# RWKV scan inverse: the power W also kept folded to 32 columns, spread by ScalarE

## The chip, the cores and the metric

The kernel runs on one core of a Trainium2 chip. The metric is the time of one execution on the device in microseconds, as the median of several runs.

## The reference

The network has two blocks; the change lies in the second layer of the second block, in its RWKV mixer. For each of 16 heads of width 64 and in both directions of time (z), a state S of 64 x 64 is carried over 768 positions: 256 of context and then 512 of the sequence.

```python
def _wkv_step(S, inp):
    r_t, w_t, k_t, v_t, a_t, b_t = inp
    sa = jnp.einsum('zbhvk,zbhk->zbhv', S, a_t)
    S = S * w_t[..., None, :] + sa[..., :, None] * b_t[..., None, :] + v_t[..., :, None] * k_t[..., None, :]
    return S, jnp.einsum('zbhvk,zbhk->zbhv', S, r_t)
```

Here w is the decay, k the modified key, a = -kk the negated unit key and b = kk times the learned rate. Because sa depends on the state that earlier positions left, a chunk of positions can be done at once only after a triangular system has been solved.

## The kernel before

`rwkv_scan` (from line 3538) cuts the 768 positions into 12 chunks (STEPS) of 64 (CH). Partitions 0 to 63 hold the forward direction, 64 to 127 the backward one, so that every small product is issued twice, on two quarters of the array (`mmul`). For each head three kinds of work are done, and written out in one order for each engine:

- the factors (`factor_part`): exponentials of the summed decays, the scaled keys and rates, made for the next head (`ahead`) while this head is inverted. On ScalarE they are five operations over 768 columns, in slots 0 to 4; for head 0 they run ahead of everything.
- the inverse: for each chunk, I minus a strictly triangular 64 x 64 matrix is inverted. `UNITS` lists 30 units. There are seven stages (PRODUCTS), and each has three groups (NG) of four chunks; n counts the 21 pairs of stage and group. Stage 0 (FIRST) joins blocks of two, and stages 1 to 3 square the power W and multiply the running inverse with it; W and the inverse are block diagonal with blocks of 32 there. Stage 4 (LAST_POWER) does the last multiplication, 5 (OUTER) and 6 (FINAL) join the two blocks of 32. Stages 1 to 3 are split into two units of two chunks each, the others take one unit a group.
- the walk: the state goes through the 12 chunks of the head before (`walk`). A step has three parts: `walk_state` on TensorE, then `walk_x` on ScalarE (line 3781, a copy of 64 columns); `walk_solve`, then `walk_sa` (line 3785, a scaled copy); `walk_share`, then `walk_sm` (line 3790). `WALK_PARTS` deals 26 of these parts out over the units, one behind each unit or none. Head 0 has no walk beside it, and the last head's walk follows the scan.

In a squaring (n of stage 1 to 3) the stationary operand of TensorE is Z, W turned, and the moving one is the row WR of a chunk: 64 columns of W, and 32 columns with the running inverse folded, its two blocks of 32 side by side, since the rest is zero. So a product of 96 columns gives the next power and what is added to the inverse. At the unit that ends a group ScalarE copies the power from the bank to WR (`copy_power`, line 3852). VectorE, which waits for that copy, adds the folded part (line 3962) and turns the power into Z (line 3949, called from `turn_product`) for the group's next stage, three products later.

The order on each engine is this. TensorE, for unit k: the product, then the walk part k - 1, then the squares' product of the next head (line 4031 by way of `mmul`, in slot 5). ScalarE, for unit k: the power copy if the unit ends a group, then the copy of walk part k - 1, then in every second unit a factor slot. VectorE, in units that end a group: the add and the turn of the group before, then a piece of the factors. GpSimd makes masked copies at a head's start and spreads the folded inverse over both blocks before stage 5 (line 3760). Semaphores connect them: `inv_ready` (product done), `z_copied` (copy done), `r_added`, `t_made` (turned).

SyncE loads the tables `masks`, `join` and `eye` at the scan's start (line 3699); `join[:, 3]` holds a 1 in each row and column of the same block of 32. GpSimd waits for all three before its first operation, `km` (line 3726), and `kh` (line 3731) follows. TensorE issues `keep_clock` products (line 93, 13 ahead of head 0's squares and 16 behind them, two records each).

## Time and profile before

| | |
|---|---|
| median of 3 runs | 4006.78 us |
| the runs | 4006.78, 4009.26, 3999.78 us |
| the profiled execution | 4001.04 us |
| its span | 3999.2 us, 76514 instructions |
| TensorE matmul busy | 3689.2 us, 92% |
| TensorE weight load busy | 2635.5 us, 66% |
| VectorE busy | 2316.2 us, 58% |
| ScalarE busy | 1210.3 us, 30% |
| GpSimd busy | 1289.5 us, 32% |

The shares are means over the whole network; the scan of the change fills about 560 us of it. A view of busy time by stretch, and the timeline of one engine, show what limits the scan itself. In a timeline a row has the start, the duration, the engine, the line, the operation, the tiles written and read, the shape and the count of merged instructions; the bracket gives the engine's idle time ahead of it and what ended it. A matmul of 32-bit numbers shows as two records. scan_WR, scan_Z and so on are the tiles of the scan, walk_memory those that the walk still needs when the scan is over, head_memory the inputs of a head.

### The profile page before, as it was taken

To read this page: it belongs to the slowest core of one execution; us is meant where nothing else is said; L and a number is where in the kernel's file an instruction comes from. 1 tells how busy PE (TensorE), PEld (TensorE's weight loads), DVE (VectorE), ACT (ScalarE), POOL (GpSimd) and SP (SyncE) were. 2 spreads that over 40 slices of the span, in tenths; PEclk is the share of its full clock that TensorE was granted. 3 is DMA by queue.
4 is the path that set the end of the run, shared out by engine and by line. 5 is a ranking of instruction groups with operands and counts; after the bars stand their busy time and mean duration, and the time that the engine had idled before them with its cause. 6 is when DMAs were issued, how large, how long until landed. Compare 5 with 4: busy or idle time off the path is not lost. (4 is left out here: it accounts for less than half of the span.)

```text
span 3999.2 us, 76514 instructions
## 1 busy us (share of the span) xinstructions
PE 3689.2 (92%) x30402; PEld 2635.5 (66%) x30402; DVE 2316.2 (58%) x3880; ACT 1210.3 (30%) x2668; POOL 1289.5 (32%) x1004
## 2 busy tenths in 40 slices
PE   8888999898999999899999998898999999899887
PEld 6667778757787798778344444783899997633332
DVE  4568982545986345566344444767777775533333
ACT  3352222344222322332111111224455554111112
POOL 4453445434445355474000000340555552000000
PEclk9999999998999999999999999999999998899999
DMA  4214543302554132234999997255433334599997
GB/s 129 57 54 168 186 155 100 105 1 89 174 182 160 61 106 76 87 131 183 407 420 420 420 420 308 84 186 200 125 91 92 88 96 148 218 376 421 421 421 307
DMA packets 231184, 787.42 MB, mean 197 GB/s; under 512 B 56008, under 2 KB 64024, under 8 KB 171136
## 3 DMA queue, kind: packets, MB, share of 16 engines
q1 hardware_dynamic: 225008, 764.05, 51.4%
q0 software_dynamic: 5328, 19.40, 1.2%
q8 instruction: 200, 3.28, 0.3%
q14 instruction: 72, 0.59, 0.0%
q10 hardware_dynamic: 576, 0.09, 0.0%
HBM read 736.08 MB, written 47.38 MB: 196 GB/s over the span
## 5 line engine op out<-in xcount | busy, mean ns | idle before, releaser
L3011 ACT ACT_TABLE_LOAD x32 | 41.1, 1283 | 519.6 <-PE moe1e_p_u L2957 262.7
L2887 POOL DMA_INDIRECT moe0e_xg<-moe_h,moe_first_rows x20 | 18.9, 947 | 541.1 <-DVE moe_first_rows L3044 535.4
L1227 DVE SCALAR_TENSOR_TENSOR f0u_ada<-hT,condition,f0u_ada 128x512 f32<-128x512 f32 x168 | 189.0, 1195 | 0.4 <-DVE f0u_ada L1227 0.4
L373 POOL TENSOR_TENSOR gmi_w_lo<-gmi_rows_w,gmi_w_hi 128x512 fp32r<-128x512 f32 x64 | 120.2, 1879 | 159.5 <-ACT gmi_w_hi L415 159.5
L1227 DVE SCALAR_TENSOR_TENSOR f1u_ada<-hT,condition,f1u_ada 128x512 f32<-128x512 f32 x168 | 157.8, 1007 | 13.4 <-DMA hT<-in_ada_w_dram 12.9
L4031 PE MATMUL scan_bank<-scan_WR,scan_Z 64*64 64x96 f32 (+1 forms) x3072 | 162.3, 237 | 3.1 <-DVE scan_Z L3949 3.0
L373 POOL TENSOR_TENSOR p_w_lo<-p_rows_w,p_w_hi 128x512 fp32r<-128x512 f32 (+3 forms) x88 | 113.1, 1286 | 160.7 <-ACT p_w_hi L415 160.7
L2887 POOL DMA_INDIRECT moe1e_xg<-moe_h,moe_first_rows x17 | 16.0, 940 | 453.1 <-DVE moe_first_rows L3044 447.4
L1159 POOL TENSOR_TENSOR f0u_w_lo<-f0u_w,f0u_w_hi 128x1024 fp32r<-128x1024 f32 x42 | 114.8, 2754 | 138.0 <-ACT f0u_w_hi L1175 138.0
L1159 POOL TENSOR_TENSOR f1u_w_lo<-f1u_w,f1u_w_hi 128x1024 fp32r<-128x1024 f32 x42 | 113.7, 2726 | 139.1 <-ACT f1u_w_hi L1175 139.1
L2984 PE MATMUL moe0e_p_y<-moe_ring,moe0e_gatedT 128*64 128x512 f32 x608 | 134.7, 594 | 7.8 <-ACT moe0e_gatedT L3013 7.8
L373 POOL TENSOR_TENSOR rp_w_lo<-rp_rows_w,rp_w_hi 128x512 fp32r<-128x512 f32 x48 | 79.9, 1665 | 166.2 <-ACT rp_w_hi L415 166.2
L4031 PEld LDWEIGHTS scan_bank<-scan_WR,scan_Z 64*64 64x64 f32 x3072 | 129.8, 134 | 4.6 <-DVE scan_Z L3949 4.3
L2984 PE MATMUL moe1e_p_y<-moe_ring,moe1e_gatedT 128*64 128x512 f32 x512 | 115.1, 602 | 10.8 <-DVE x L3040 9.4
L2957 PE MATMUL moe0e_p_g<-gm_uT,moe0e_xT 128*64 128x512 f32 x444 | 118.1, 600 | 1.6 <-ACT moe0e_xT L3005 0.8
L4031 PE MATMUL scan_bank<-walk_memory 64*64 64x64 f32 x1708 | 113.4, 223 | 4.7 <-ACT walk_memory L3790 2.2
L2957 PE MATMUL moe0e_p_u<-gm_uT,moe0e_xT 128*64 128x512 f32 x444 | 116.2, 592 | 0.0
L440 DVE CAST gmi_x_hi<-hT 128x768 fp32r<-128x768 f32 x64 | 42.9, 670 | 125.0 <-PE gmi_bank L362 124.7
L2984 PEld LDWEIGHTS moe0e_p_y<-moe_ring,moe0e_gatedT 128*64 128x64 f32 x608 | 49.5, 137 | 84.3 <-issue 68.9
L415 ACT ACTIVATE gmi_w_hi<-gmi_rows_w 128x512 fp32r<-128x512 f32 x64 | 40.4, 632 | 195.8 <-PE gmi_bank L362 194.0
L2177 POOL TENSOR_TENSOR gmo_w_lo<-gmo_w,gmo_w_hi 128x512 fp32r<-128x512 f32 x64 | 96.6, 1527 | 9.2 <-ACT gmo_w_hi L2313 9.2
L440 DVE CAST p_x_hi<-hT 128x512 fp32r<-128x512 f32 x88 | 40.6, 461 | 99.0 <-PE p_bank L362 98.4
(912 smaller groups left out, 11363.7 us busy)
## 6 DMA issues: line engine op xcount, KB each, us to landing
moe_ring<-in_moe_w_down_dram SPq DMA_DIRECT2D x140, 1024.0 KB, 18.3
gm_uT<-in_moe_w_gu_dram SPq DMA_DIRECT2D x111, 1024.0 KB, 18.0
moe_ring<-in_moe_w_gu_dram SPq DMA_DIRECT2D x102, 1024.0 KB, 21.8
walk_memory<-in_moe_w_gu_dram SPq DMA_DIRECT2D x60, 1024.0 KB, 24.5
hT<-in_ada_w_dram SPq DMA_DIRECT2D x48, 1024.0 KB, 6.8
f0u_w<-in_ffn_w_gate_up_dram SPq DMA_DIRECT2D x22, 1024.0 KB, 4.9
f1u_w<-in_ffn_w_gate_up_dram SPq DMA_DIRECT2D x22, 1024.0 KB, 4.9
gmi_rows_w<-in_ga_w_in_dram SPq DMA_DIRECT2D x64, 256.0 KB, 2.6
```

The costliest lines, as they stand in the source:

```text
L373: nc.gpsimd.tensor_tensor(w_lo[t % 2][:, 0:width], w[t % RAW][:, 0:width], w_hi[t % 2][:, 0:width], ALU.subtract).then_inc(w_lo_made, 1)
L415: nc.scalar.activation(w_hi[t % 2][:, 0:width], w[t % RAW][:, 0:width], ACT.Copy).then_inc(w_hi_made, 1)
L440: nc.vector.tensor_copy(x_hi[t % 2][:, tok], hT[:, k, tok]).then_inc(x_hi_made, 1)
L1159: nc.gpsimd.tensor_tensor(w_lo[u][:, g], w[:, g], w_hi[u][:, g], ALU.subtract).then_inc(lo_made, 1)
L1227: ins = V.scalar_tensor_tensor(out=acc[:, z, :], in0=src, scalar=cond[:, n * HALF + k, z:z + 1], in1=acc[:, z, :], op0=ALU.mult, op1=ALU.add)
L2177: nc.gpsimd.tensor_tensor(w_lo[s % RING][:, half[h]], raw[(2 * s + h) % RAW][:], w_hi[s % RING][:, half[h]], ALU.subtract).then_inc(w_lo_m ...
L2887: pool.indirect_dma_start(xg[:], None, H.h, bass.IndirectOffsetOnAxis(rows[:, 0:1], 0)).then_inc(gathered, 16)
L2957: mm = nc.tensor.matmul(p[r, :], xT[:, kd, r], weights(s, half, second)[:, k, g * HID:(g + 1) * HID], start=(kd == 0), stop=(kd == KD - 1) ...
L2984: mm = nc.tensor.matmul(p_y[n][r, :], aT[:, kh, r], ring[s, half][:, k, n * BANK:(n + 1) * BANK], start=(kh == 0), stop=(kh == KH - 1), sk ...
L3011: nc.scalar.activation(sg[:], p_g[:], ACT.Silu).then_inc(silu_ready, 1)
L4031: mm = nc.tensor.matmul(out[r], lhsT[r], rhs[r], start=start, stop=stop, skip_group_check=True)
```

## The change

The power W is also kept folded: its two blocks of 32 side by side in 32 columns. WR is now 64 columns wide, 32 with W and 32 with the running inverse. Stages 1 to 3 stream 64 columns for each chunk instead of 96. Since Z has to be turned from the spread form, ScalarE writes it from the bank to a new tile Zt by two copies of 32 columns for each of four chunks, the first scaled by a column of `join` that is 1 in the rows of the first block and 0 in the others, the second the other way round; a third copy keeps the folded power in WR. In stage 0 VectorE folds Z into Zt by one add, waits for it on the new semaphore `t_half`, and turns the folded half into WR. ScalarE waits for `tables_loaded` before its first factor operation, as it now reads `join`. GpSimd's operation is written with two new names, and is the same.

```diff
--- before.py
+++ after.py
@@ -3539,7 +3539,7 @@
 
     NG = STEPS // 4
     NI = PRODUCTS * NG
-    ADDED, COPIED, TURNED = 5 * NG, 5 * NG, 6 * NG
+    ADDED, COPIED, TURNED, HALVED = 5 * NG, 5 * NG, 6 * NG, 1 * NG
     FIRST, LAST_POWER, OUTER, FINAL = 0, 4, 5, 6
     UNITS = [(n, part) for n in range(NI) for part in ((0, 4),) * (n // NG not in (1, 2, 3)) + ((0, 2), (2, 4)) * (n // NG in (1, 2, 3))]
     TURNS_BEFORE = (1, 2, 2, 3)
@@ -3579,7 +3579,8 @@
         R = [sb("R0", [P, STEPS, CH]), last.R]
         off, off_outer = (sb(n, [P, STEPS, CH]) for n in ("off", "off_outer"))
         Z = sb("Z", [P, STEPS, CH])
-        WR = sb("WR", [P, STEPS, CH + CH // 2])
+        WR = sb("WR", [P, STEPS, CH])
+        Zt = sb("Zt", [P, STEPS, CH])
         full = sb("full", [P, STEPS, CH])
         Sm, X, SA = last.Sm, last.X, last.SA
         w_raw, w_hi, w_lo = sb("w_raw", [P, BANK]), sb("w_hi", [P, BANK], F32R), sb("w_lo", [P, BANK], F32R)
@@ -3593,7 +3594,7 @@
         bon_psum = bank[7][:, NT * HK:NT * HK + NT]
         names = ("sq_ready ss_ready exp_ready bd_ready pb_ready pb_masked scaled r_joined r_ready consts_made "
                  "tr_ready tr_copied t_made t1_made at_ready "
-                 "off_ready outer_ready inv_ready z_copied r_added r_folded r_full eed_made "
+                 "off_ready outer_ready inv_ready z_copied r_added r_folded r_full t_half eed_made "
                  "bon_ready bon_read bonus_done bonus_shifted km_made kh_made factor_step tables_loaded "
                  "raw_loaded bon_half hi_made lo_made w_stored").split()
         s = {n: st.sem(n) for n in names} | last.sems | ahead_of.sems
@@ -3617,13 +3618,13 @@
         def one(n):
             return bank[INV_BANK[n % 4]][:, 0:4 * CH].rearrange("p (c t) -> p c t", c=4)
 
-        def wide(n):
-            return bank[INV_BANK[n % 4]][:, 0:4 * (CH + CH // 2)].rearrange("p (c t) -> p c t", c=4)
-
         def narrow(n):
             return bank[INV_BANK[n % 4]][:, 0:2 * CH].rearrange("p (c t) -> p c t", c=4)
 
-        power, folded = slice(0, CH), slice(CH, CH + CH // 2)
+        power, folded = slice(0, CH // 2), slice(CH // 2, CH)
+
+        def spread(x):
+            return x.rearrange("p c (o t) -> p c o t", o=1).broadcast_to([P, 4, 2, CH // 2])
 
         def by_block(x):
             return x.rearrange("p c (o t) -> p c o t", o=2)
@@ -3642,6 +3643,8 @@
 
         def over4(m):
             return m.rearrange("p (o t) -> p o t", o=1).broadcast_to([P, 4, CH])
+
+        block_masks = join[:, 3, :].rearrange("p (q o t) -> p q o t", q=1, o=2).broadcast_to([P, 4, 2, CH // 2])
 
         def heads(body):
             for h in range(HEADS):
@@ -3757,8 +3760,7 @@
                     for g in range(NG):
                         g4 = slice(4 * g, 4 * g + 4)
                         pool.wait_ge(s["r_added"], h * ADDED + adds_through(LAST_POWER * NG + g))
-                        nc.gpsimd.tensor_tensor(by_block(full[:, g4, :]), WR[:, g4, folded].rearrange("p c (o t) -> p c o t", o=1).broadcast_to([P, 4, 2, CH // 2]),
-                                                join[:, 3, :].rearrange("p (q o t) -> p q o t", q=1, o=2).broadcast_to([P, 4, 2, CH // 2]), ALU.mult).then_inc(s["r_full"], 1)
+                        nc.gpsimd.tensor_tensor(by_block(full[:, g4, :]), spread(WR[:, g4, folded]), block_masks, ALU.mult).then_inc(s["r_full"], 1)
                     if ahead is not None:
                         end_decays(ahead)
 
@@ -3849,7 +3851,9 @@
 
                     def copy_power(n):
                         act.wait_ge(s["inv_ready"], h * NI + n + 1)
-                        A(WR[:, chunks(n), power], wide(n)[:, :, power], ACT.Copy).then_inc(s["z_copied"], 1)
+                        A(WR[:, chunks(n), power], one(n)[:, :, power], ACT.Copy)
+                        A(Zt[:, chunks(n), 0:CH // 2], one(n)[:, :, power], ACT.Identity, scale=join[:, 3, 0:1])
+                        A(Zt[:, chunks(n), CH // 2:CH], one(n)[:, :, power], ACT.Identity, scale=join[:, 3, CH // 2:CH // 2 + 1]).then_inc(s["z_copied"], 1)
 
                     for k, (n, (first, end)) in enumerate(UNITS):
                         if n // NG in (FIRST, OUTER):
@@ -3862,6 +3866,7 @@
                     walk_part(walk, len(UNITS) - 1)
 
                 act.wait_ge(s["const_loaded"], 32)
+                act.wait_ge(s["tables_loaded"], 48)
                 act.wait_ge(s["consts_made"], 2)
                 for slot in range(SLOTS):
                     factor_part(0, slot)
@@ -3959,7 +3964,7 @@
                         if squares(n):
                             if n // NG == 1:
                                 dve.wait_ge(s["r_folded"], h * NG + n % NG + 1)
-                            V.tensor_tensor(WR[:, g4, folded], WR[:, g4, folded], wide(n)[:, :, folded], ALU.add).then_inc(s["r_added"], 1)
+                            V.tensor_tensor(WR[:, g4, folded], WR[:, g4, folded], one(n)[:, :, folded], ALU.add).then_inc(s["r_added"], 1)
                         elif n // NG == LAST_POWER:
                             V.tensor_tensor(WR[:, g4, folded], WR[:, g4, folded], narrow(n), ALU.add).then_inc(s["r_added"], 1)
                         else:
@@ -3971,9 +3976,11 @@
                         g4 = chunks(n)
                         if n // NG == FIRST:
                             dve.wait_ge(s["z_copied"], h * COPIED + copies_through(n))
-                            turn(WR[:, g4, power], Z[:, g4, :])
+                            V.tensor_tensor(Zt[:, g4, 0:CH // 2], Z[:, g4, 0:CH // 2], Z[:, g4, CH // 2:CH], ALU.add).then_inc(s["t_half"], 1)
+                            dve.wait_ge(s["t_half"], h * HALVED + n + 1)
+                            turn(WR[:, g4, power], Zt[:, g4, 0:CH // 2])
                         elif squares(n):
-                            turn(Z[:, g4, :], WR[:, g4, power])
+                            turn(Z[:, g4, :], Zt[:, g4, :])
                         elif n // NG == LAST_POWER:
                             dve.wait_ge(s["r_full"], h * NG + n % NG + 1)
                             turn(T[:, g4, :], full[:, g4, :])
@@ -4189,7 +4196,7 @@
                             if stage == FIRST or stage == OUTER:
                                 mm = mmul(one(n)[:, q, :], stationary[:, j, :], T[:, j, :])
                             elif squares(n):
-                                mm = mmul(wide(n)[:, q], stationary[:, j, :], WR[:, j, :])
+                                mm = mmul(one(n)[:, q, :], stationary[:, j, :], WR[:, j, :])
                             elif stage == LAST_POWER:
                                 mm = mmul(narrow(n)[:, q, :], stationary[:, j, :], WR[:, j, folded])
                             else:
```

## Rows read from the trace of the kernel before

**Rows 1.** Busy time by stretch: us, busy (instructions) by engine, clock, DMA share, GB/s.

```profile
2841.00:3322.00 481.00, 464.05 (x13472) 440.56 (x13469) 352.90 (x854) 273.19 (x838) 251.14 (x280) 1.00 0.33 88
```

**Rows 2.** Line 4031 (TensorE): what its idle time waited for, us, times.

```profile
  ACT walk_memory L3790: 16.8, 42
```

**Rows 3.** ScalarE, head 5, in order: start us, us, engine, line, operation.

```profile
2992.34 0.38 ACT L3852 ACTIVATE scan_WR<-scan_bank 128x256 f32<-128x256 f32 x1
2992.80 0.22 ACT L3790 ACTIVATE walk_memory<-scan_bank 128x64 f32<-128x64 f32 x1
...
2995.53 0.37 ACT L3852 ACTIVATE scan_WR<-scan_bank 128x256 f32<-128x256 f32 x1
2995.79 0.22 ACT L3790 ACTIVATE walk_memory<-scan_bank 128x64 f32<-128x64 f32 x1
2995.89 0.94 ACT L3809 ACTIVATE scan_e_neg<-head_memory,head_sides 128x768 f32<-128x768 f32 x1
...
2997.01 0.38 ACT L3852 ACTIVATE scan_WR<-scan_bank 128x256 f32<-128x256 f32 x1
2997.38 0.31 ACT L3785 ACTIVATE walk_memory<-scan_bank,scan_w 128x64 f32<-128x64 f32 x1
2997.59 0.92 ACT L3813 ACTIVATE scan_e_inc<-head_memory,head_sides 128x768 f32<-128x768 f32 x1
...
3005.59 0.38 ACT L3852 ACTIVATE scan_WR<-scan_bank 128x256 f32<-128x256 f32 x1 [0.34 <-PE scan_bank L4031]
3005.87 0.31 ACT L3785 ACTIVATE walk_memory<-scan_bank,scan_w 128x64 f32<-128x64 f32 x1
```

**Rows 4.** TensorE in the same head, in order of time.

```profile
2992.71 0.50 PE L4031 MATMUL scan_bank<-scan_WR,scan_Z 64*64 64x96 f32 x8
2993.04 0.28 PE L4031 MATMUL scan_bank<-scan_v,scan_pairs 64*64 64x64 f32 x4
2993.15 0.28 PE L4031 MATMUL scan_bank<-walk_memory,scan_at_rt 64*64 64x64 f32 x4
...
2999.08 1.74 PE L4031 MATMUL scan_bank<-ones,scan_sq 64*64 64x1 f32 x47
```

**Rows 5.** VectorE, an add of the new fold's shape: ns least/median/most, first and last start.

```profile
L3964 DVE TENSOR_TENSOR scan_WR<-scan_WR,scan_bank x48: 247/274/289, 2834.2 to 3349.9; 128x128 f32<-128x128 f32 x48
```

**Rows 6.** From a first turn to its use, in order of time.

```profile
2989.78 0.45 DVE L3949 STREAM_TRANSPOSE scan_WR<-scan_Z 128x256 f32<-128x256 f32 x1 [0.95 <-ACT scan_Z L3848]
...
2991.10 0.50 PE L4031 MATMUL scan_bank<-scan_WR,scan_Z 64*64 64x96 f32 x8
```

**Rows 7.** ScalarE in head 0, which has no walk beside it.

```profile
2831.39 0.38 ACT L3852 ACTIVATE scan_WR<-scan_bank 128x256 f32<-128x256 f32 x1 [1.70 <-PE scan_bank L4031]
```

**Rows 8.** The start of the scan, in order of time.

```profile
2797.13 5.89 PE L93 MATMUL scan_bank<-identity 128*128 128x128 f32 x26 [1.63 <-PEq L4794]
2797.46 1.28 ACT L3800 ACT_TABLE_LOAD   x1 [1.32 <-DVE scan_oneminus L3876]
...
2799.59 0.92 ACT L3803 ACTIVATE scan_sq<-head_memory,head_cols 128x768 f32<-128x768 f32 x1
2800.42 1.01 ACT L3807 ACTIVATE scan_t<-head_memory,scan_oneminus,head_cols 128x768 f32<-128x768 f32 x1
...
2802.95 1.61 PE L4031 MATMUL scan_bank<-ones,scan_sq 64*64 64x1 f32 x48
2804.49 3.84 PE L93 MATMUL scan_bank<-identity 128*128 128x128 f32 x32
...
2806.60 1.81 POOL L3726 TENSOR_TENSOR scan_km<-head_memory,scan_t 128x768 f32<-128x768 f32 x1 [109.35 <-DMA scan_eye<-in_rw_eye_dram]
...
2810.73 0.33 PE L4031 MATMUL scan_bank<-walk_memory,scan_bh 64*64 64x64 f32 x4 [2.40 <-POOL scan_kh L3731]
```

**Rows 9.** Busy time by stretch around a fall of the granted clock.

```profile
2834.00:2836.00 2.00, 0.84 (x22) 0.65 (x20) 1.36 (x5) 0.00 (x0) 1.42 (x2) 1.00 0.96 235
2838.00:2841.00 3.00, 3.00 (x64) 3.00 (x66) 0.66 (x2) 0.72 (x2) 1.36 (x1) 0.56 0.30 93
```

## Prediction

> **What bounds the kernel now.** I first asked for the busy time of each engine in a stretch. The scan runs from about 2797 to 3360 us; from head 1 to head 14 the stretch of 481 us shows TensorE matmuls busy 96% of it, weight loads 92%, VectorE 73%, ScalarE 57%, at the full granted clock, 2.4 GHz [rows 1]. That looks bound by TensorE. But a matmul's busy time holds its latency, so I then asked what TensorE's matmuls and loads of line 4031 waited for: ScalarE's small copies of the walk (the other head's state recurrence, interleaved with the inverse) head the list, with 16.8 us at line 3790 alone [rows 2], and only the idle time that latency doesn't cover is counted there. So I read one head row by row on ScalarE [rows 3] and TensorE [rows 4].
>
> A walk step is a ring: TensorE makes x, ScalarE copies it, TensorE makes sa, ScalarE scales it, TensorE makes ds, ScalarE copies it to Sm, and the next step starts. All three copies stand in ScalarE's queue behind what the inverse puts there. At a unit that ends a squaring, the queue holds the power copy (line 3852), then the walk's copy, then in some units a 768-column factor op. TensorE has the walk's product ready about when the power copy is issued: the 64-column copies at 2995.79 and the one at 3005.87 start 0.26 and 0.28 us after the power copy, that is, as soon as ScalarE can take another instruction [rows 3]. There a longer power copy delays the ring at once. TensorE's own work between two legs (half a squaring product and a walk part) fits into the ring. I read the scan as bound by this ring through ScalarE's queue, with TensorE close behind.
>
> **The change, part by part.** Products: each squaring product streams 64 columns instead of 96. Eight matmul records of 96 columns take TensorE from 2992.71 to 2993.04, 0.33 us; four of 64 columns take it from 2993.04 to 2993.15, so eight take 0.23 [rows 4]. A half unit saves 0.10 us; there are 18 in a head, 1.8 us, and 29 us over 16 heads if all of it counted. The number of weight loads stays.
>
> Power copy: one copy of 256 columns becomes a copy of 128 and two scaled ones of 128. I take the time from one start to the next, since ScalarE overlaps the tail of one with the next. A 256-column copy holds the queue for 0.26 us (2995.53 to 2995.79), a 64-column one for 0.10 (2995.79 to 2995.89), a scaled 64-column one for 0.21 (2997.38 to 2997.59) [rows 3]. That is 0.00083 us a column; a copy of 128 then holds it 0.16, a scaled one 0.26, together 0.68, and what is behind comes 0.42 us later. The trace has no scaled 128-column instruction; bounds are three copies at the 64-column price (0.10 + 2 x 0.21 = 0.52, +0.26) and three at the 256-column one with the scale's 0.11 added twice (3 x 0.26 + 0.22 = 1.00, +0.74). I take +0.42, between its two nearest rows. The Trainium skill, page "ScalarE: Activation LUTs", section "What ACT_TABLE_LOAD costs", prices an ACTIVATE at 186 ns plus 0.833 ns a column, 93 ns more for each pointer operand, and 93 ns of overlap; by it the step would be +0.48, some 7 us more in the sum. Its column price agrees with the rows; its fixed part is 16 to 20 ns above them (239 against 0.22 us, 399 against 0.38), and the rows decide.
>
> What of it is on the path: of the nine power copies of a head, the time from the copy's start to the walk copy behind it falls in three kinds: 0.26 to 0.28 us three times, 0.32 to 0.37 three times, 0.44 to 0.46 twice (four of the eight pairs stand in the rows: 0.46, 0.26, 0.37 and 0.28, the others are like them) [rows 3]; the ninth precedes the 48 matmuls of the next head's squares, 1.74 us of TensorE alone that give ScalarE time to catch up [rows 4], so it counts nothing. The delay is 0.68 less the gap: 3 x 0.41 + 3 x 0.33 + 2 x 0.23 = 2.7 us. The copy itself starts up to 0.10 us sooner because its product is shorter; eight times 0.8, and a little more where the first half of the next product is shorter too: I put the net at 1.8 us a head. It accumulates, since the delayed copy feeds the next leg and nothing waits elsewhere; the factor ops behind it only move along. Fifteen heads have a walk beside them: 27 us. Bounds: 0.4 us a head if the legs overlap better than I read, 3.8 if all nine pay 0.42.
>
> The Z chain: the copies' end moves by about 0.4 us, so VectorE's add and turn do too. Z is used three products later, and between a group's copies lie 4.7 us (2992.34 to 2997.01) [rows 3]: cover is there. At the end of stage 3 it isn't, but the walk is late by as much at the same place, so it is counted once. VectorE's added fold in the first stage is like line 3964's add of the same shape, 0.27 us [rows 5], and its wait on itself holds the turn and the factor parts behind it; the turn shrinks from 0.45 us by something between nothing and half. Before, the first turn of head 5 starts at 2989.78 and TensorE uses it from 2991.10 [rows 6]: 0.87 us of slack after its end covers at most 0.3. I cost it at nothing; without that cover it would be 0.3 x 16 = 5 us.
>
> Head 0 has no walk; there ScalarE waits for TensorE (1.70 us before one copy) [rows 7] and the loop product, copy, turn is the limit: +0.4 latency against 0.2 saved on each of three stages, +0.7 us, bounds -2 to +2.
>
> The new wait: ScalarE reads the 0/1 column from the join table, so it now waits for the three tables before head 0's factors. The last one lands only when GpSimd's first op gets going, at 2806.60. Behind the wait stand the table load, which began at 2797.46, and the five factor ops. The third, t1, ended 3.97 us after the load began (2800.42 + 1.01 - 2797.46); from 2806.60 on it ends at 2810.57, and GpSimd's km, which waits for it, moves from 2806.60 by 3.97 us, and kh, which released TensorE's first pair product at 2810.73, with it [rows 8]. TensorE's other way: the square, ScalarE's second op, ended 3.05 us after the load began (2799.59 + 0.92), so now at 2809.65; then the squares' matmuls for 1.54 us (2802.95 to 2804.49) and the 32 clock-keeping ones for 3.84: 2815.0, +4.3 [rows 8]. After its idle time TensorE may also come back at the speed of the 13 clock-keeping matmuls ahead of it, whose 26 records took 5.89 us, 0.23 each against 0.12: the 32 would take 7.2, +7.7 [rows 8]. I take +5, bounds 4.0 and 8.
>
> Sum: 27 + 0.7 + 5 = 33 us on the profiled execution's 4001.04 = 4034. That execution lies 5.7 us under the median of 4006.78; the mean of the four times shown is 4004.2, and to it the sum is 4037. I forecast 4036 us.
>
> **Rivals.** (1) TensorE's issue is the bound: the 29 us saved count, ScalarE's 0.42 us hides in its 43% idle share, and only the start's 5 us is lost: 4004 - 29 + 5 = 3980. For it: the 96% [rows 1]. Against: the waits for ScalarE inside that time [rows 2], and walk copies issued the moment ScalarE is free [rows 3]. The Trainium skill, page "Trace Analysis", section "Identifying the Most-Contended Engine", says to judge TensorE by the busy share of its weight loads and to improve the most contended engine first; here that share is 92%, so by that rule this rival would hold. Chance 0.10. (2) Both hide: the copies' delay and the products' gain nearly cancel leg by leg (the delay's low bound 0.4 us a head, 6 us, with the start's 5): 4004 + 11 = 4015, at the edge of what can be told. For it: the longest gaps of 0.46 leave only 0.12 net of the 0.10. Chance 0.12. (3) The clock: where TensorE had been busy only 0.84 of 2 us, the granted clock was 0.56 a little later [rows 9]. If wider waits bring that about once in each head, for 3 us at half speed, 1.5 us x 15 = 22 us come on top: 4058. Against: 481 us are 14 heads of 34.4; 96% of that, less the 1.8 saved, over 36.2 still is 86%. Chance 0.08. It needs the forecast's own mechanism first.
>
> **How the numbers follow.** The forecast has 0.70; its own range, from 1.0 us a head and 4 at the start (4023) to 2.7 and 8 (4053). About 0.3%, 12 us, is what can be told from no change. Slower: the forecast, the clock, and a little of rival 2, 0.80. Same: most of rival 2, 0.10. Faster: 0.10. To leave out no more than 2 in 10, the range goes from 4013 to 4058.
>
> **What would show it.** Line 3852's place in the trace should hold three ScalarE rows that hold the queue 0.16 + 0.26 + 0.26 us; the walk's copy behind them should start 0.68 us after the first in nearly every unit; a head should take 1.8 us more; eight 64-column records of the squaring 0.23 us; the waits of TensorE for lines 3785 to 3790 should grow. Head 0's first pair product should start 4 to 8 us after 2810.73. I am wrong if the walk copies still follow by 0.3 us, if a head gets shorter, or if the first ScalarE row of the scan still begins near 2797.

## The result, and the profile after

The changed kernel takes 4035.8 us, the median of six runs (4033.06 to 4038.38), beside 4005.43 us for six runs of the kernel before (3999.78 to 4009.26). The ratio is 1.0077, with a 95% interval of 1.0064 to 1.0090: slower, by 30 us. The forecast was 4036. The profiled execution took 4033.06 us, with a span of 4031.2 against 3999.2. The sum came out nearly right, but not every term did, and one miss was hidden by chance, as the end of this section shows.

Busy time from the end of head 0 to the end of head 14, all fourteen heads between them; the view is that of [rows 1], whose stretch is 481 us, 1.0 us short of the fourteen heads' 482.0 before:

```profile
2846.70:3353.80 507.10, 462.34 (x13504) 428.12 (x13502) 363.81 (x896) 312.91 (x1092) 248.91 (x280) 1.00 0.31 84
```

TensorE's matmuls fell from 96% to 91% of the stretch and its weight loads from 92% to 84%, while the stretch grew by 25 us. ScalarE rose from 57% to 62%, no more. No engine is full, and the time still grew: what grew is waiting. TensorE's line of products (4038 now), the same stretch, with what its idle time waited for (us, times), which answers to [rows 2]:

```profile
  ACT walk_memory L3792: 47.6, 83
  ACT walk_memory L3787: 33.7, 102
  ACT walk_memory L3783: 7.7, 28
```

The same view of the kernel before has, behind the row of [rows 2]:

```profile
  ACT walk_memory L3785: 8.3, 31
  ACT walk_memory L3781: 6.0, 28
```

The waits for the walk's three copies went from 31.1 us to 89.0 in fourteen heads (idle time of matmuls and of weight loads, both in the sum). By the busy times above and in [rows 1], the weight loads' idle time alone went from 40.4 us (481.00 - 440.56) to 79.0 (507.10 - 428.12): 38.5 us more waiting, against 12.4 us less work.

Why the copies came late stands in ScalarE's rows of head 5, the same units as in [rows 3] (start us, us, engine, line):

```profile
3004.85 0.32 ACT L3787 ACTIVATE walk_memory<-scan_bank,scan_w 128x64 f32<-128x64 f32 x1
3005.04 0.29 ACT L3854 ACTIVATE scan_WR<-scan_bank 128x128 f32<-128x128 f32 x1
3005.21 0.38 ACT L3855 ACTIVATE scan_Zt<-scan_bank,scan_join 128x128 f32<-128x128 f32 x1
3005.46 0.39 ACT L3856 ACTIVATE scan_Zt<-scan_bank,scan_join 128x128 f32<-128x128 f32 x1
3005.71 0.25 ACT L3792 ACTIVATE walk_memory<-scan_bank 128x64 f32<-128x64 f32 x1
3005.81 0.97 ACT L3805 ACTIVATE scan_sq<-head_memory,head_cols 128x768 f32<-128x768 f32 x1
...
3008.65 0.29 ACT L3854 ACTIVATE scan_WR<-scan_bank 128x128 f32<-128x128 f32 x1
...
3009.31 0.27 ACT L3792 ACTIVATE walk_memory<-scan_bank 128x64 f32<-128x64 f32 x1
...
3012.27 0.30 ACT L3854 ACTIVATE scan_WR<-scan_bank 128x128 f32<-128x128 f32 x1
...
3012.93 0.28 ACT L3783 ACTIVATE walk_memory<-scan_bank 128x64 f32<-128x64 f32 x1
```

From start to start the three copies hold the queue 0.17 + 0.25 + 0.25 = 0.67 us. The walk's copy follows the first of them by 0.67, 0.66 and 0.66 us in the three units shown, where it followed the power copy by 0.46, 0.26 and (last unit) 0.49 before. The gaps that differed before are now all alike, with no idle time in brackets: ScalarE's queue alone sets them. Over the fourteen heads all 117 gaps with a walk copy behind the three are 0.66 to 0.68 us, where before they ran from 0.26 to 0.49. Over these five copies, from one scaled walk copy to the walk copy behind the fifth, 8.08 us pass (3004.85 to 3012.93); before it was 7.00:

```profile
2992.06 0.32 ACT L3785 ACTIVATE walk_memory<-scan_bank,scan_w 128x64 f32<-128x64 f32 x1
...
2999.06 0.22 ACT L3781 ACTIVATE walk_memory<-scan_bank 128x64 f32<-128x64 f32 x1
```

The products did get shorter. TensorE, the same head, for [rows 4]: eight records of 64 columns are issued in 0.23 us, as forecast.

```profile
3005.50 0.40 PE L4038 MATMUL scan_bank<-scan_WR,scan_Z 64*64 64x64 f32 x8
3005.73 0.28 PE L4038 MATMUL scan_bank<-scan_v,scan_pairs 64*64 64x64 f32 x4
```

VectorE at the first stage, for [rows 5] and [rows 6]: the new fold, then the turn.

```profile
3002.57 0.47 DVE L3979 TENSOR_TENSOR scan_Zt<-scan_Z 128x128 f32<-128x128 f32 x1 [0.95 <-ACT scan_Z L3850]
3003.07 0.31 DVE L3954 STREAM_TRANSPOSE scan_WR<-scan_Zt 128x128 f32<-128x128 f32 x1
...
3004.05 1.00 DVE L3979 TENSOR_TENSOR scan_Zt<-scan_Z 128x128 f32<-128x128 f32 x1
```

The fold takes 0.47 us, not the 0.27 of the add in [rows 5], and the third one of a head 1.00. The first turn now ends 0.81 us after the fold began; before it took 0.45. The product that uses it starts at 3003.89, still 0.51 us after that end: the cover held. The part of a head ahead of the squarings, in which the fold stands, takes 12.63 us before and after, and none of TensorE's waits in the fourteen heads is for a turned Z.

The start, for [rows 8], all engines, in order of time:

```profile
2793.89 3.14 PE L93 MATMUL scan_bank<-identity 128*128 128x128 f32 x26 [1.63 <-PEq L4801]
...
2802.74 1.28 ACT L3802 ACT_TABLE_LOAD   x1 [9.85 <-DMA scan_eye<-in_rw_eye_dram]
...
2804.88 0.92 ACT L3805 ACTIVATE scan_sq<-head_memory,head_cols 128x768 f32<-128x768 f32 x1
...
2805.85 2.73 PE L4038 MATMUL scan_bank<-ones,scan_sq 64*64 64x1 f32 x48 [8.82 <-ACT scan_sq L3805]
...
2806.86 1.82 POOL L3729 TENSOR_TENSOR scan_km<-head_memory,scan_t 128x768 f32<-128x768 f32 x1 [112.88 <-ACT scan_t L3809]
...
2808.50 5.95 PE L93 MATMUL scan_bank<-identity 128*128 128x128 f32 x32
...
2814.38 0.33 PE L4038 MATMUL scan_bank<-walk_memory,scan_bh 64*64 64x64 f32 x4
```

From the first clock-keeping product to the first pair product it was 13.6 us before (2797.13 to 2810.73) and is now 20.5: the new wait costs 6.9 us. And the clock, a view of busy time by stretch as [rows 9], at the start and in head 0:

```profile
2805.80:2808.50 2.70, 2.65 (x48) 2.64 (x49) 1.20 (x2) 2.70 (x4) 1.64 (x1) 0.50 0.47 108
...
2832.00:2846.00 14.00, 12.98 (x224) 12.33 (x224) 10.57 (x33) 5.55 (x19) 4.99 (x5) 0.50 0.49 135
```

How far each head is can be read from the adds that end it (three to a head): two rows of before, for the running inverse of even and of odd heads, and the two of after, each with its least, median and most ns and its first and last start.

```profile
L3968 DVE TENSOR_TENSOR scan_R<-scan_full,scan_bank x24: 420/422/423, 2839.9 to 3323.2; 128x256 f32<-128x256 f32 x24
L3968 DVE TENSOR_TENSOR walk_memory<-scan_full,scan_bank x24: 420/422/423, 2874.1 to 3354.5; 128x256 f32<-128x256 f32 x24
```

```profile
L3973 DVE TENSOR_TENSOR scan_R<-scan_full,scan_bank x24: 420/422/423, 2845.0 to 3353.8; 128x256 f32<-128x256 f32 x24
L3973 DVE TENSOR_TENSOR walk_memory<-scan_full,scan_bank x24: 420/422/422, 2881.6 to 3387.3; 128x256 f32<-128x256 f32 x24
```

The last start of the first row is the end of head 14, that of the second the end of head 15. With the third add of head 0 (2841.2 and 2846.7):

| us | before | after | more | forecast |
|---|---|---|---|---|
| start of the scan | 2797.1 | 2793.9 | -3.2 | none |
| to the first pair product | 13.6 | 20.5 | +6.9 | +5 |
| head 0 | 30.5 | 32.3 | +1.8 | +0.7 |
| heads 1 to 14 | 482.0 | 507.1 | +25.1 | +25.2 |
| head 15 | 31.3 | 33.5 | +2.2 | +1.8 |
| from there to the end of the span | 644.7 | 643.9 | -0.8 | none |

The scan costs 36 us, not 33. That the span grew by 32 only is luck of the profiled execution: it reached the scan 3.2 us earlier, on code that is the same. In the fourteen profiled executions of this study the scan begins anywhere from 2793.9 to 2804.7 us.

### The profile page after: what moved, and what is told of

Same layout as the page of the kernel before. It is cut to its first block and busy times, and to the rows that moved or that the text cites. A ratio compares the mean times of both kernels' runs of the same rounds, so it can differ in the third digit from the quotient of the medians.

```text
span 4031.2 us, 76852 instructions
## 1 busy us (share of the span) xinstructions
PE 3688.5 (91%) x30402; PEld 2625.4 (65%) x30402; DVE 2318.4 (58%) x3928; ACT 1257.1 (31%) x2956; POOL 1286.5 (32%) x1004
## 5 line engine op out<-in xcount | busy, mean ns | idle before, releaser
L1227 DVE SCALAR_TENSOR_TENSOR f1u_ada<-hT,condition,f1u_ada 128x512 f32<-128x512 f32 x168 | 141.6, 909 | 19.5 <-DMA hT<-in_ada_w_dram 19.1
L4038 PE MATMUL scan_bank<-scan_WR,scan_Z 64*64 64x64 f32 (+1 forms) x3072 | 140.3, 223 | 3.2 <-DVE scan_Z L3954 1.9
L4038 PEld LDWEIGHTS scan_bank<-scan_WR,scan_Z 64*64 64x64 f32 x3072 | 117.3, 139 | 4.3 <-DVE scan_Z L3954 2.5
L4038 PEld LDWEIGHTS scan_bank<-walk_memory 64*64 64x64 f32 x1708 | 84.2, 134 | 29.3 <-ACT walk_memory L3787 10.8
L415 ACT ACTIVATE gmi_w_hi<-gmi_rows_w 128x512 fp32r<-128x512 f32 x64 | 40.4, 632 | 196.0 <-PE gmi_bank L362 194.2
```

Of the source, the lines that this page charges most:

```text
L415: nc.scalar.activation(w_hi[t % 2][:, 0:width], w[t % RAW][:, 0:width], ACT.Copy).then_inc(w_hi_made, 1)
L1227: ins = V.scalar_tensor_tensor(out=acc[:, z, :], in0=src, scalar=cond[:, n * HALF + k, z:z + 1], in1=acc[:, z, :], op0=ALU.mult, op1=ALU.add)
L4038: mm = nc.tensor.matmul(out[r], lhsT[r], rhs[r], start=start, stop=stop, skip_group_check=True)
```

## The experiments

The texts on record call the forecast's reading theory A: the walk's ring runs through ScalarE's queue and what stands there ahead of a walk copy delays it. Its chief rival is that TensorE's issue is the bound. Each kernel was timed beside the kernel before. The parts of a head are medians over heads 1 to 14, between TensorE's rows, by stage. Before has 12.63 us from the last add of the head before to the first squaring product, 7.98 from there to the next head's squares, 1.32 for these, 4.81 from the last of them to stage 4, 2.76 for stage 4 and 4.73 for the rest. After has 8.97, 5.26 and 3.10 in the second, fourth and fifth place and the others as before: that is where the 1.8 us lie. "A head" is the sum of these parts, 34.23 us before and 36.0 after; it leaves out what befalls single heads only, such as a stretch at the granted clock of 0.50. Whole heads have a mean of 34.43 and 36.22.

**The copies alone.** The kernel before, with its 96-column products, but with the power copied by three operations of 128 columns (two scaled by ones, the last into a spare tile).

```diff
-A(WR[:, chunks(n), power], wide(n)[:, :, power], ACT.Copy).then_inc(s["z_copied"], 1)
+A(WR[:, chunks(n), 0:CH // 2], wide(n)[:, :, 0:CH // 2], ACT.Copy)
+A(WR[:, chunks(n), CH // 2:CH], wide(n)[:, :, CH // 2:CH], ACT.Identity, scale=S.ones[:, 0:1])
+A(spare[:, chunks(n), :], wide(n)[:, :, 0:CH // 2], ACT.Identity, scale=S.ones[:, 0:1]).then_inc(s["z_copied"], 1)
```

> The kernel before, its 96-column products and its Z chain kept; only the power copy is made by three ScalarE operations of 128 columns (a copy, a scaled copy of the other half, a third scaled one into a spare tile), so the queue is held 0.68 instead of 0.26 us, and no table is waited for. Theory A, the walk's ring waits behind ScalarE's queue: the delays of 3 x 0.41 + 3 x 0.33 + 2 x 0.23 = 2.7 us a head come without the shorter products' 0.8 to 1.0, 15 heads: 40 us slower than before (35 to 48), a head 36.7 to 37.0 us. Theory B, TensorE's issue or VectorE's Z chain is the bound and the walk has slack: under 10 us slower.

Measured: 4039.5 us beside 4009.9, ratio 1.0079 [1.0062, 1.0096]. That is 30 us, short of the 35 expected at least, though the scans of the two profiled executions differ by 37.5. Fourteen heads take 516.9 us, a mean of 36.92, 2.5 more than before. ScalarE's rows of head 5:

```profile
3004.15 0.31 ACT L3786 ACTIVATE walk_memory<-scan_bank,scan_w 128x64 f32<-128x64 f32 x1
3004.43 0.28 ACT L3853 ACTIVATE scan_WR<-scan_bank 128x128 f32<-128x128 f32 x1
3004.61 0.36 ACT L3854 ACTIVATE scan_WR<-scan_bank,ones 128x128 f32<-128x128 f32 x1
3004.86 0.37 ACT L3855 ACTIVATE scan_spare<-scan_bank,ones 128x128 f32<-128x128 f32 x1
3005.11 0.23 ACT L3791 ACTIVATE walk_memory<-scan_bank 128x64 f32<-128x64 f32 x1
...
3012.61 0.23 ACT L3782 ACTIVATE walk_memory<-scan_bank 128x64 f32<-128x64 f32 x1
```

The five copies now take 8.46 us from walk copy to walk copy, 1.46 more than the 7.00 of before. The forecast's way of counting, 0.68 less the old gap, gives 0.22 + 0.33 + 0.42 + 0.31 + 0.19 = 1.47 for these five. The part up to the squares grew by 1.27 us (9.25 for 7.98), as the first four of these make; what the forecast had too much of lies behind the squares. The price of the copies is shown, at 2.5 us a head where the forecast had 2.7, and so is that nothing else of the change is needed for it.

**The products alone.** After, with one unscaled copy of 256 columns in the place of the three and the tables waited for behind head 0's factors. It leaves the mask out and doesn't write the folded power into WR.

```diff
-A(WR[:, chunks(n), power], one(n)[:, :, power], ACT.Copy)
-A(Zt[:, chunks(n), 0:CH // 2], one(n)[:, :, power], ACT.Identity, scale=join[:, 3, 0:1])
-A(Zt[:, chunks(n), CH // 2:CH], one(n)[:, :, power], ACT.Identity, scale=join[:, 3, CH // 2:CH // 2 + 1]).then_inc(s["z_copied"], 1)
+A(by_block(Zt[:, chunks(n), :]), spread(one(n)[:, :, power]), ACT.Copy).then_inc(s["z_copied"], 1)
```

> The changed kernel, tables late, but ScalarE does one unscaled copy of 128 columns, spread to 256, into Zt and leaves out the copy of the folded power and the 0/1 scale (so the power isn't kept and Z isn't block diagonal): 64-column products and the one-instruction queue time of before, 0.26 us. Theory A (walk ring behind ScalarE): only what lets the copy start sooner counts, 0.8 to 1.0 us a head: 10 to 16 us faster than before. Theory B (TensorE's issue is the bound): all 18 x 0.10 us a head: 27 to 30 us faster. If VectorE's added fold in stage 0 costs: near 0.

Measured: 4003.3 us beside 4009.9, ratio 0.9984 [0.9975, 0.9994], less than theory A's 10 to 16 us and theory B's 27 to 30. A head takes 33.92 us, 0.3 less than before; that is an undisturbed one, and of this one profile only: two of the fourteen had 3.4 and 6.8 us at the granted clock of 0.50 and took 36.14 and 37.86, and the mean is 34.65. TensorE's idle time in fourteen heads:

```profile
  ACT walk_memory L3792: 23.1, 42
  issue: 14.8, 33
  ACT walk_memory L3787: 11.4, 46
  ACT walk_memory L3783: 7.2, 26
```

With every product of stages 1 to 3 a third shorter, the waits for ScalarE rose from 31.1 us to 41.7 in this list: part of the time saved became waiting. The 29 us of the first rival aren't there. Nor is theory A's own 0.8 us a head: the part up to the squares is 7.98 us, as before to the last digit, and the 0.3 lie behind the squares. In the first part walk copies, power copies and 768-column factor operations stand in ScalarE's queue nearly without a gap (two of 0.16 us in head 5), so a shorter product gains nothing there.

From the kernel with three copies to the change, whose heads differ by the products and the fold of stage 0, the gain is 36.92 - 36.22 = 0.7 us a head by the means, more than 0.3. A likely reason, which no run tried, is that the same saving is worth more when the product is what ScalarE's next copy waits for.

**The start alone.** After, with the wait for the tables moved behind head 0's factors on ScalarE.

```diff
-                act.wait_ge(s["tables_loaded"], 48)
                 act.wait_ge(s["consts_made"], 2)
                 for slot in range(SLOTS):
                     factor_part(0, slot)
+                act.wait_ge(s["tables_loaded"], 48)
                 heads(body)
```

> The changed kernel with ScalarE's wait for the tables moved from ahead of head 0's factors to behind them, where the first scaled copy needs it. If the start cost what its trace shows (first pair product 20.54 us after the first table was issued, 13.64 before): 7 us less than the changed kernel, +24 us against before; perhaps 2 more if TensorE then also keeps the full clock in head 0. If the table's landing is hidden by something else that is late: no difference, +31.

Measured: 4037.0 us beside 4009.9, ratio 1.0068 [1.0052, 1.0085]. The start came back: ScalarE's first operation and TensorE's pair product:

```profile
2798.49 1.28 ACT L3802 ACT_TABLE_LOAD   x1 [1.31 <-DVE scan_oneminus L3881]
```

```profile
2798.16 4.77 PE L93 MATMUL scan_bank<-identity 128*128 128x128 f32 x26 [1.62 <-PEq L4801]
...
2811.88 0.33 PE L4038 MATMUL scan_bank<-walk_memory,scan_bh 64*64 64x64 f32 x4 [3.69 <-POOL scan_kh L3734]
```

The first pair product stands 13.7 us behind the first clock-keeping one, as before, and GpSimd sets it again. So the moved wait does cost 6.8 us. The whole scan, from its start to the end of head 15, gained only 2.1 us all the same (591.3 against 593.4): head 0 took 0.5 us more, and heads 1 to 14 took 4.2 more, with the same 36.0 for an undisturbed head and four stretches at the granted clock of 0.50 in them against one. Where such a stretch, 3.4 us long, fell between the squares and stage 4, that part became 0.8 us longer (6.07 for 5.26). The ratios of the two kernels overlap, so the 2 us aren't told from nothing; that the stretches are a consequence of the start isn't shown.

**The order in ScalarE's queue.** If the copies hurt by standing ahead of the walk's copy, they could stand behind it. Done with the change (its tables late as above) and with the kernel before:

```diff
-                        if squares(n) and end == 4:
-                            copy_power(n)
                         walk_part(walk, k - 1)
+                        if squares(n) and end == 4:
+                            copy_power(n)
```

> The changed kernel, tables late, and in ScalarE's order the walk's copy stands ahead of the three power copies of the same unit instead of behind them. Theory A: the 0.42 us no longer delay the walk copy itself, only the next one where a factor operation follows too (4 of 9 units, by up to 0.3): 15 to 28 us less than tables late, so -4 to +9 us against before. Theory C, the later end of the power copy (VectorE's turn, the next product) is what costs: the power copy now starts later still, 0 to 10 us more than tables late.

> The kernel before with ScalarE's walk copy put ahead of its one power copy. Theory A: the walk copies that started 0.26 to 0.28 us after the power copy because the queue was held gain at most what the product before them left, 0 to 0.2 us in 3 of 9 units: 0 to 8 us faster. Theory C (the power copy's end counts): slower by 0 to 10 us, as it starts up to 0.4 us later.

Measured: with the change 4074.7 us, ratio 1.0166 [1.0147, 1.0185], with a median head of 39.9; with the kernel before 4018.2 beside 4000.8, ratio 1.0042 [1.0028, 1.0057], a head 35.3. Every range expected for the two was missed, those of theory C too. Theory A as it stood falls here: it had taken the wait behind the power copy for the whole matter.

The first of the two numbers isn't all the order's. In 13 of its 14 heads the granted clock was 0.50 for 3.4 to 10.2 us, as here in head 4 (a view of busy time by stretch):

```profile
2988.10:2998.30 10.20, 10.02 (x202) 9.83 (x198) 4.88 (x15) 5.27 (x20) 1.92 (x1) 0.50 0.40 102
```

The one head without such a stretch took 37.74 us. By that head, 1.7 of the 3.9 us above the change's 36.0 go with the order and the rest with the clock: this is what the forecast's third rival described, wider waits and then the half clock, though the change itself has one such stretch in fourteen heads. The second kernel has none in them, so its 1.1 us a head is the order alone. Its ScalarE, in head 5:

```profile
2998.84 0.32 ACT L3785 ACTIVATE walk_memory<-scan_bank,scan_w 128x64 f32<-128x64 f32 x1 [0.43 <-PE scan_bank L4031]
2999.05 0.38 ACT L3852 ACTIVATE scan_WR<-scan_bank 128x256 f32<-128x256 f32 x1
2999.31 1.02 ACT L3807 ACTIVATE scan_t<-head_memory,scan_oneminus,head_cols 128x768 f32<-128x768 f32 x1
3000.23 0.22 ACT L3790 ACTIVATE walk_memory<-scan_bank 128x64 f32<-128x64 f32 x1
```

ScalarE now stands idle for 0.43 us until TensorE has the walk's product, and the power copy goes only then, with the factor operation behind it, which holds the queue for 0.92 us; the next walk copy waits for both. In the old order the power copy filled that idle time. Two readings were left: C, the later power by itself costs the time, through VectorE and the next product; D, it is the factor operation, pushed back against the next walk copy. To part them, the factor operations were moved to the units that have no power copy, in the kernel before, and then the order was swapped there too.

```diff
-                        if ahead is not None and k % 2 == 0 and k:
-                            factor_part(ahead, k // 2 - 1)
+                        if ahead is not None and k % 2 == 1 and k >= 3:
+                            factor_part(ahead, (k - 3) // 2)
```

> The kernel before with ScalarE's five factor operations one unit later, in units that hold no power copy. It is the base for the next run. If what fills the queue per group counts: within 10 us of before, either side.

> As the last, and the walk's copy ahead of the power copy. Theory D (walk first cost 1.1 us a head because the power copy had filled the time in which ScalarE waits for the walk's product, and then pushed back the factor operation of the same unit and the walk copy behind that): with no factor operation in that unit, the step from the last run costs 0 to 5 us instead of 15. Theory C (the power copy's later end itself costs, through VectorE's turn and the next products): it costs the same 10 to 17 us.

Measured: factors moved 4014.5 us beside 4005.4, ratio 1.0027 [1.0011, 1.0042]; the order swapped as well 4007.0, ratio 1.0006 [0.9997, 1.0016], 7.5 us less. The two intervals overlap a little, but the part up to the squares, where the swap acts, went from 8.55 us to 7.73. ScalarE in the swapped one:

```profile
2999.33 0.21 ACT L3790 ACTIVATE walk_memory<-scan_bank 128x64 f32<-128x64 f32 x1
2999.43 0.38 ACT L3852 ACTIVATE scan_WR<-scan_bank 128x256 f32<-128x256 f32 x1
2999.97 0.22 ACT L3781 ACTIVATE walk_memory<-scan_bank 128x64 f32<-128x64 f32 x1 [0.16 <-PE scan_bank L4031]
```

With no factor operation behind it, the power copy ends before the next walk copy is due (0.16 us of idle time in between), and the swap costs nothing. C asked for a cost of 10 us or more: as the account of the whole it falls. D holds in its direction; it had allowed a small cost where there was a gain. Against the kernel before, the first part gained 0.25 us (7.73 for 7.98), and stage 4 lost it again (3.08 for 2.76). That loss is C's after all: TensorE now waits in stage 4 for VectorE's turn of Z, which comes behind the power copies of stage 3, 0.47 us a head (matmuls and loads). With the swap alone it was 0.45, and neither the kernel before nor the one with the factors moved has this wait. From the list of fourteen heads:

```profile
  DVE scan_Z L3949: 6.6, 28
```

So the swap was kept for stages 1 and 2 alone, and tried in two kernels: the one before with the factor operations moved, here, and the one with the spread on GpSimd, further down.

```diff
+                        early = n // NG in (1, 2)
+                        if early:
+                            walk_part(walk, k - 1)
                         if squares(n) and end == 4:
                             copy_power(n)
-                        walk_part(walk, k - 1)
+                        if not early:
+                            walk_part(walk, k - 1)
```

> A version meant to beat both: the kernel before, ScalarE's factor operations in units without a power copy, and the walk's copy first in the stages 1 and 2 alone (in stage 3 the power copy's end feeds the path to stage 5). From the two runs before it: 0.25 us a head gained ahead of the squares, nothing lost behind them: 3 to 5 us faster than before (ratio about 0.999). If the order in stage 3 made no difference: the same as walk first everywhere, +1.5 us.

Measured: 4001.9 us beside 4004.0, ratio 0.9995 [0.9986, 1.0004]. The part up to the squares is 0.25 us shorter (7.73), as expected, stage 4 kept its 2.76, and the wait for Z is gone; 14 or 15 times 0.25 is 4 us, and the times don't tell it from no change.

**The spread on another engine.** If ScalarE's queue is what the change lacks, the spread can be made elsewhere, with ScalarE left a single copy of 128 columns. On VectorE, by a masked product ahead of the turn, or by four turns of 32 partitions straight into Z's blocks:

```diff
-turn(Z[:, g4, :], Zt[:, g4, :])
+V.tensor_tensor(by_block(Zt[:, g4, :]), spread(WR[:, g4, power]), block_masks, ALU.mult).then_inc(s["t_half"], 1)
+dve.wait_ge(s["t_half"], h * HALVED + n + 1)
+turn(Z[:, g4, :], Zt[:, g4, :])
```

```diff
-turn(Z[:, g4, :], Zt[:, g4, :])
+for q in range(4):
+    r, o = slice(32 * q, 32 * q + 32), 32 * (q % 2)
+    t = V.transpose(Z[r, g4, o:o + 32], WR[r, g4, power])
+t.then_inc(s["t_made"], 1)
```

> The changed kernel, tables late; ScalarE copies only the folded power, 128 columns (0.17 us of its queue instead of 0.67), and VectorE spreads it from WR to Zt by one masked multiply, waits for it and turns it as now. Theory A: the walk copy comes 0.09 us sooner than before the change and the products are shorter: 15 to 25 us faster than before. Rival: VectorE, 73% busy before, gets 9 x 0.45 us and 3 x 0.34 more in a head of 34 us and becomes the bound: 0 to 30 us slower than before.

> As the last, but VectorE turns the folded power straight into the two diagonal blocks of Z by four turns of 32 partitions (Z's other blocks stay zero from stage 0); no spread at all. Theory A: 15 to 30 us faster than before if a turn of 32 partitions and 128 columns takes about 0.2 us or overlaps; if each takes the 0.31 us of a 128-partition turn of 128 columns, VectorE gets 9 x 0.8 us more a head and is the bound: 0 to 40 us slower.

Measured: 4057.2 us beside 4000.8, ratio 1.0128 [1.0108, 1.0147], and 4094.1, ratio 1.022 [1.020, 1.024], both beyond what the expectations allowed. What TensorE waited for in the first of them:

```profile
  DVE scan_Z L3952: 64.1, 100
```

The wait is VectorE's turn now. Its masked product takes 0.42 us a group; the four small turns take 0.30 us each, 1.2 a group against the 0.44 of one large turn. The part up to the squares is a little shorter than before (7.88 and 7.87 us), but from there to stage 4 VectorE is late (6.14 and 7.14 us for 4.81), and in stage 4 as well (4.24 and 5.45 for 2.76). Here too the clock adds to it: every one of the fourteen heads has time at the granted clock of 0.50, 3.4 us in the first of the two and 3.4 to 6.8 in the second, mostly in stage 4 and behind it, and the part behind it takes 5.51 and 5.83 us for 4.73.

On GpSimd, which is busy for half of the scan, with VectorE's turn moved behind its piece of the factors so that the spread has time, and GpSimd's own factor operations dealt out between the spreads:

```diff
+for n in range(NG, 4 * NG):
+    pool.wait_ge(s["z_copied"], h * COPIED + copies_through(n))
+    nc.gpsimd.tensor_tensor(by_block(Zt[:, chunks(n), :]), spread(WR[:, chunks(n), power]), block_masks, ALU.mult).then_inc(s["spread_made"], 1)
...
+dve.wait_ge(s["spread_made"], h * 3 * NG + n - NG + 1)
 turn(Z[:, g4, :], Zt[:, g4, :])
```

> The changed kernel, tables late; ScalarE copies only the folded power (0.17 us of its queue), GpSimd, which is busy half of a head, spreads it from WR to Zt (about 0.73 us, line 3760's price), and VectorE turns it as now, but behind its factor piece of that unit. If the ring through ScalarE's queue is the bound and Z has the slack of 3 to 4 us: 5 to 15 us faster than before the change. If Z's way over GpSimd is too long (GpSimd's 1.8 and 2 us factor operations stand between): 5 to 40 us slower.

Measured: 4005.7 us beside 4005.4, ratio 1.0003 [0.9993, 1.0012]: the 30 us are back, with the narrow products kept, though not the 5 to 15 us beyond that were hoped for. A spread takes GpSimd 0.9 us, beside other work. The parts are 7.88 and 4.59 us where before has 7.98 and 4.81, but stage 4 takes 3.18 against 2.76, and the gain is used up: TensorE waits there for VectorE's turn of Z, 8.1 us in fourteen heads. With the factor operations moved and the order swapped in stages 1 and 2 as above:

> The same order on top of the version in which GpSimd spreads the power: shorter products and 0.17 us of ScalarE's queue, with walk first in stages 1 and 2: 0.3 to 0.6 us a head less than that version, so 2 to 9 us faster than before. If ScalarE's queue no longer is what the ring waits for once its copy is that short: no difference from that version, 0 us against before.

Measured: 4010.9 us beside 4004.0, ratio 1.0014 [1.0005, 1.0023], a head 34.6: 7 us slower, where 2 to 9 faster were expected. The part up to the squares is the shortest of all (7.59 us); behind them it is 5.13 and 3.18. There TensorE waits for the turn of Z more than for any other thing:

```profile
  DVE scan_Z L3964: 22.1, 52
```

So stage 4 takes about 3.1 us for two reasons. In the changed kernel TensorE waits there for ScalarE's scaled walk copy, 1.05 us a head where before has 0.24; in the two kernels with the spread on GpSimd, as in the two versions of the kernel before with the walk's copy first in all three stages, it is the turn of Z, 0.45 to 0.63 us a head where before has none. Of the kernels that do the whole work none is told faster than the one before.

## Why the prediction was right, and where it wasn't

**What bounds the scan.** Shown by two runs: longer copies with the old products cost 2.5 us a head, shorter products with one short copy give 0.3. It is the ring through ScalarE's queue, though TensorE's weight loads were busy 92%. The list of what TensorE waits for, small as its 31 us looked, told more than that share: a third of the squaring's columns taken away moved a head by 0.3 us of 34. The number of weight loads stayed the same in that run, and fewer of them weren't tried. The Trainium skill, page "Perfetto Trace Analysis", section "Identifying the Most-Contended Engine", says to judge TensorE's headroom by the busy share of its weight loads, beside the share of peak work that it does, and to optimize the most contended engine first. Here the share led to the first rival, which the runs don't bear out. But the reading "ready when ScalarE is" was only half of it: the walk copies also wait behind the factor operations, and the power copy ahead of them partly filled time in which ScalarE would have waited for TensorE. Behind stage 3 the power copy's end counts as well, through Z. A prediction from that reading, that the walk's copy first would be no loss in the kernel before, failed by 17 us.

**Products.** The size is right (0.23 us for eight records). The gain of 0.8 to 0.9 us a head was too big: 0.7 beside the three copies, 0.3 without them.

**Power copy.** The step of 0.42 us came out as 0.41 (0.67 - 0.26), and the walk's copy at 0.66 to 0.67 us, for 0.68. By the figures of the Trainium skill, page "ScalarE: Activation LUTs", section "What ACT_TABLE_LOAD costs", the step is an estimated +0.48. The trace agrees with the page's column price, but shows less for the fixed part (0.22 us for 64 columns, where the figures make 0.24), so the rows were the better guide.

**The path.** 2.7 us a head was too big as well: 2.5 measured. Two terms were each too large by 0.2 us and cancelled, so the net of 1.8 us a head, the main term, was right (25.1 us in fourteen heads for 25.2), and its split was not. That the copy ahead of the next head's squares counts nothing is borne out: with three copies the five of the first part cost 1.46 us together, that one's 0.19 included, while ScalarE's idle time behind it, waiting for TensorE, fell from 1.86 to 1.66 us (medians; head 5 of the kernel before alone has 2.14).

**The last head** has no squares behind its third stage, and gave 2.2 us where the sum had 1.8 like the others.

**The Z chain** cost nothing, as said, but by less room than said: the fold was sized after the wrong row, 0.27 us for 0.47. The nearest shape wasn't the nearest operation: line 3964 reads one operand from the bank, the fold both from SBUF. Cover left: 0.51 us.

**Head 0**: +1.8 us for +0.7, near the upper bound of 2. The profile shows the cause's likely name, not its proof: the granted clock is 0.50 from 2832 to 2846, 14 us at 1.2 GHz, where before had 3 us near it ([rows 9]). In the other runs, the two with more work on VectorE apart, head 0 took 30.5 to 31.1 us with 3.4 us at that clock and 32.8 to 33.8 with 10 to 17, among these 33.3 in the kernel before with nothing but its factor operations moved.

**The start**: +6.9 us for +5, inside the bounds of 4 and 8. Of the ways that were priced, GpSimd's wasn't the limit: km began at 2806.86, and kh, behind it, ended at 2810.76, 3.6 us before the pair product. The limit was TensorE's other way, at 1.2 GHz: after 8.8 us of idle time, squares' matmuls of 2.65 us (2805.85 to 2808.50) for 1.54, and 32 clock-keeping ones of 5.88 (2808.50 to 2814.38) for 3.84. The forecast had that case at +7.7 and chose between it and +4.3. That the tables come with GpSimd's first operation also missed: they were there at 2802.74, 8.85 us after the scan's start, where [rows 8] has 9.47 for GpSimd's first operation.

**The third rival**, the clock, did not come with the change: heads 1 to 14 have one stretch of 3.4 us at 0.50, in head 5, which made it 0.8 us longer. It did come in the runs with still longer waits, the change with the walk's copy first and the two with the spread on VectorE.

So three small terms (start, head 0, last head) were short by 3.4 us together, and the profiled execution's earlier arrival hid it. The medians differ by 30 us, the scan of the profiled pair by 36: how much of the difference is the arrival, which varies by some 10 us between executions, can't be said from one pair.

## What to carry to other kernels

In a ring of small operations through an in-order queue, price each added operation by the time from start to start and by the gap it fills: the queue's idle time may be used by the very operation that seems to stand in the way. An engine that is busy 92% may still have nothing to give; see first what its waits would do if it were faster. And look at the granted clock of every run before a cost is put down to its edit. Last, move a side job to an engine with real room: against the run with narrow products and one unmasked copy (33.9 us a head), the spread cost 0.4 us a head on GpSimd, at 0.9 us a piece, but 2.1 on ScalarE and 3.8 on VectorE, some 0.8 of the last with the clock.

## What the runs showed of the hardware

- VectorE's add of two SBUF operands of 128 x 128 took 0.47 us where the add with one operand from the bank, of the same shape, takes 0.27; and 1.00 us for the third of a head, in heads 1 to 15, each time while GpSimd was in the middle of a 1.32 us operation (line 3716, from 3003.58 in head 5). In head 0, where that operation began 0.3 us later than the fold, the fold took 0.47. The cause of the difference wasn't tried.
- A turn of 32 partitions x 128 costs VectorE 0.30 us, where one of 128 x 256, eight times the data, costs 0.44: four of them for a group were 0.76 us dearer than one.
- After 8.8 us without work (2797.0 to 2805.85) TensorE took 2.65 us for what it did in 1.54 before, at a granted clock of 0.50, which is 1.2 GHz. In head 0 the clock stood at 0.50 for 14 us though the matmuls were busy 12.98 of them.
- In the change with the walk's copy first, whose TensorE waits for ScalarE's walk copies and for Z had grown from 89 us to 124 in fourteen heads, 13 of these heads had 3.4 to 10.2 us at 0.50; in the change with the tables late, four had 3.4 us.
